# Latent up-projections of the later layers as three products of split parts

**Profiler page.** How to read it: one execution, slowest core, us unless ns; L and a number is a source line. 1 busy time by engine, 2 the same in 40 slices (tenths; PEclk the granted TensorE clock), 3 DMA queues, 4 the chain that set the end, 5 groups by cost and what they waited for, 6 DMA issues and landing times.

```text
span 2035.6 us, 39732 instructions
## 1 busy us (share of the span) xinstructions
PE 1984.1 (97%) x13320; PEld 1799.6 (88%) x13320; DVE 1507.4 (74%) x3594; ACT 1096.2 (54%) x2256; POOL 201.8 (10%) x208
## 2 busy tenths in 40 slices
PE   8999999999999999999999999999999999999998
PEld 7769999999888899999898888988889888899997
DVE  5766697888778788888865577787776557777775
ACT  3243666998444444444564556544446455655444
POOL 0000397665000000000000000000000000000000
PEclk9999999999999999999999999999999999999999
DMA  8344655444765777777645433466664543345552
GB/s 311 127 135 147 228 174 172 142 143 142 264 240 192 244 288 288 282 279 284 210 158 174 157 112 116 162 252 237 223 221 153 177 157 104 118 162 183 184 182 101
DMA packets 109454, 388.23 MB, mean 191 GB/s; under 512 B 12160, under 2 KB 16528, under 8 KB 108304
## 3 DMA queue, kind: packets, MB, share of 16 engines
q1 hardware_dynamic: 95040, 335.40, 48.2%
q10 hardware_dynamic: 14288, 51.25, 7.3%
HBM read 379.76 MB, written 6.82 MB: 190 GB/s over the span
## 4 chain that ended last, share of the span: by engine, by line
PE 76%; DVE 10%; issue 6%; POOL 3%; ACT 2%; DVEq 2%; ACTq 1%; DMA 0%; POOLq 0%
PE bank L822 12%; PE bank L830 12%; PE bank L827 12%; PE bank L872 7%; PE bank L875 7%; PE bank L878 7%; POOL part_lo L1733 3%; PE bank L624 3%; PE bank L940 3%; DVE part_lo L1860 2%; PE bank L779 1%; PE bank L1084 1%; DVE part_lo L2197 1%; PE bank L1040 1%; PE bank L1122 1%
## 5 line engine op out<-in xcount | busy, mean ns | idle before, releaser
L1312 ACT ACTIVATE part_hi<-ring 128x512 fp32r<-128x512 f32 x1096 | 674.5, 628 | 394.3 <-PE bank L827 233.3
L1860 DVE TENSOR_TENSOR part_lo<-ring,part_hi 128x512 fp32r<-128x512 f32 x722 | 479.0, 687 | 172.9 <-ACT part_hi L1312 164.4
L822 PE MATMUL bank<-u_hi,part_hi 128*128 128x256 f32 x1872 | 539.9, 288 | 6.2 <-POOL part_lo L1733 3.4
L830 PE MATMUL bank<-u_hi,part_lo 128*128 128x256 f32 x1872 | 525.4, 281 | 0.0
L827 PE MATMUL bank<-u_lo,part_hi 128*128 128x256 f32 x1872 | 524.1, 280 | 0.0
L822 PEld LDWEIGHTS bank<-u_hi,part_hi 128*128 128x128 f32 x1872 | 351.9, 188 | 16.2 <-POOL part_lo L1733 4.6
L827 PEld LDWEIGHTS bank<-u_lo,part_hi 128*128 128x128 f32 x1872 | 352.3, 188 | 3.0
L830 PEld LDWEIGHTS bank<-u_hi,part_lo 128*128 128x128 f32 x1872 | 354.0, 189 | 0.0
L2197 DVE TENSOR_TENSOR part_lo<-ring,part_hi 128x512 fp32r<-128x512 f32 x300 | 204.2, 688 | 99.4 <-ACT part_hi L1312 93.9
L872 PE MATMUL bank<-part_hi,w_hi 128*128 128x512 f32 x688 | 269.2, 391 | 4.2 <-DVE w_lo L2427 2.4
L875 PE MATMUL bank<-part_hi,w_lo 128*128 128x512 f32 x688 | 268.0, 390 | 0.0
(11 more groups left out here) (296 smaller groups left out, 2916.7 us busy)
## 6 DMA issues: line engine op xcount, KB each, us to landing
ring<-stream_dram SPq DMA_DIRECT2D x606, 512.0 KB, 3.4
arena<-ada_dram ACTq DMA_DIRECT2D x96, 512.0 KB, 4.5
acts_kept<-act SPq DMA_DIRECT2D x32, 128.0 KB, 3.6
arena<-acts_kept SPq DMA_DIRECT2D x4, 1024.0 KB, 5.6
xT<-x_dram SPq DMA_DIRECT2D x4, 256.0 KB, 5.6
arena<-mem_dram SPq DMA_DIRECT2D x1, 1024.0 KB, 9.3
arena<-keys_dram SPq DMA_DIRECT2D x1, 1024.0 KB, 7.6
x_kept<-xT SPq DMA_DIRECT2D x1, 1024.0 KB, 10.1
```

Source lines behind the costliest of these rows:

```text
L822: m = pe.matmul(o, hi, u(cc), start=first, stop=False)
L830: m = pe.matmul(o, lo, u(cc), start=False, stop=last)
L1312: act.activation(part_hi[:, h % 4, 0:width], ring[:, n % RING, (h % 2) * width:(h % 2 + 1) * width], ACT.Copy).then_inc(hi_ready, 1)
L1860: v.tensor_tensor(part_lo[:, h % 4, :], ring[:, n % RING, (h % 2) * 512:(h % 2 + 1) * 512], part_hi[:, h % 4, :], ALU.subtract).then_inc(l ...
```

**Timings so far.**

| | before |
| --- | --- |
| median of three runs | 2037.74 us |
| the profiled execution's own time | 2037.45 us |
| its span | 2035.6 us |
| TensorE matmul busy | 1984.1 us (97%) |
| VectorE busy | 1507.4 us (74%) |
| ScalarE busy | 1096.2 us (54%) |
| GpSimd busy | 201.8 us (10%) |
| granted TensorE clock, mean | 0.995 |

**Reference program.**

```python
proj = u @ w_in[l]
fox_qkv, fox_f, mla_ql, mla_kvl, mla_kr, sb_qkv, gate_logit = jnp.split(proj, SPLIT_POINTS, axis=-1)
...
cq = rms_norm_2(mla_ql, g_mla_q[l])                      # 256 tokens x 384
q = to_heads(cq @ w_mla_uq[l], MLA_HEADS)                # 384 -> 8 heads x (64 + 32)
q_nope = q[..., :MLA_NOPE]
q_rope = apply_rope(q[..., MLA_NOPE:], cos[:, None], sin[:, None])
ckv = rms_norm_2(mla_kvl, g_mla_kv[l])                   # 256 tokens x 256
kv = to_heads(ckv @ w_mla_ukv[l], MLA_HEADS)             # 256 -> 8 heads x (64 + 64)
k_nope, mla_v = kv[..., :MLA_NOPE], kv[..., MLA_NOPE:]
```

**Change tried.** The latents after their norms are split by ScalarE (`latent_hi`) and VectorE (`latent_lo`), at fixed steps of the projections ahead. The up-projection weights become 12 more pieces in the sequence of split halves: eight of 384 columns (one query tile each), two of 512 (two key tiles each) and two of 512 (one chunk of values each). TensorE makes every product of the up-projections as three of split parts. ScalarE splits the first four pieces behind the projections ahead, and one of the other eight ahead of each of the eight query evictions.

```diff
@@ -72,15 +72,22 @@
     int(x) for x in np.cumsum([0, W_IN_QK, 2, 2, 2, 2, PEER_Q, 8]))
 U_QL, U_KVL, U_FKR, U_FQK, U_FV, U_SQK, U_SV, U_END = (int(x) for x in np.cumsum([0, 3, 2, 1, 8, 4, 8, 4]))
 U_SIDE = U_FQK + 2
-LH_IN, LH_GATE, LH_WO, LH_OUT, LH_FFN, L_HALVES = (
-    int(x) for x in np.cumsum([0, 2 * U_END, 48, 24, 16, 6 * FT]))
+LH_IN, LH_UQ, LH_UK, LH_UV, LH_GATE, LH_WO, LH_OUT, LH_FFN, L_HALVES = (
+    int(x) for x in np.cumsum([0, 2 * U_END, 8, 2, 2, 48, 24, 16, 6 * FT]))
 assert all(h % 4 == 0 for h in (PQ_HALVES, PEER_HALVES, LH_GATE, LH_WO, LH_OUT, LH_FFN, L_HALVES))
 
 
-def slot_of_half(h):
+def place_of_half(h):
+
     if h >= LH_GATE:
-        return L_GATE + (h - LH_GATE) // 2
-    return h // 2 if h // 2 < U_FKR else h // 2 + L_FQK - U_FQK
+        return L_GATE + (h - LH_GATE) // 2, (h % 2) * 512, 512
+    if h >= LH_UV:
+        return L_UV + h - LH_UV, 0, 512
+    if h >= LH_UK:
+        return L_UK + h - LH_UK, 0, 512
+    if h >= LH_UQ:
+        return L_UQ + (h - LH_UQ) // 2, (h % 2) * 384, 384
+    return (h // 2 if h // 2 < U_FKR else h // 2 + L_FQK - U_FQK), (h % 2) * 512, 512
 
 
...
         y_lo = nc.alloc_sbuf_tensor_at("y_lo", [P, 12, S], F32R, offset=arena_at + 4 * kr_at)
         m_hi = nc.alloc_sbuf_tensor_at("m_hi", [P, DC, S], F32R, offset=arena_at + 4 * fqk_at)
         m_lo = nc.alloc_sbuf_tensor_at("m_lo", [P, DC, S], F32R, offset=arena_at + 4 * sqk_at)
+        latent_hi = nc.alloc_sbuf_tensor_at("latent_hi", [P, 5, S], F32R, offset=arena_at + 4 * latent_hi_at)
+        latent_lo = nc.alloc_sbuf_tensor_at("latent_lo", [P, 5, S], F32R, offset=arena_at + 4 * latent_at)
         FW = S + 2
         f_hi = nc.alloc_sbuf_tensor_at("f_hi", [P, DC, FW], F32R, offset=arena_at + 4 * gates_at)
...
@@ -1032,26 +1030,43 @@
                 for j in range(8):
                     project(U_SQK + j, LT_SQK + j)
                 project_tokens(U_SV, LT_SV)
-                pe.wait_ge(cq_ready, l + 1)
+                pe.wait_ge(latent_low, l * 2 + 2)
+
+                def latent_tile(h, col, t, chunks, src, begins):
+
+                    b = free_bank(T_LAYER + t, tiles)
+                    pe.wait_ge(lo_ready, before + (h + 1))
+                    for c in range(chunks):
+                        w = slice(col + c * P, col + (c + 1) * P)
+                        hi, lo = part_hi[:, h % 4, w], part_lo[:, h % 4, w]
+                        m = pe.matmul(b[:, 0:S], hi, latent_hi[:, src + c, :], start=c == 0, stop=False)
+                        if c == 0 and begins[0]:
+                            m.then_inc(slot_begun, 1)
+                        m = pe.matmul(b[:, 0:S], hi, latent_lo[:, src + c, :], start=False, stop=False)
+                        if c == 0 and begins[1]:
+                            m.then_inc(half_begun, 1)
+                        m = pe.matmul(b[:, 0:S], lo, latent_hi[:, src + c, :], start=False, stop=c == chunks - 1)
+                    m.then_inc(tile_full, 1)
+
                 for j in range(8):
-                    w = slot(S_LAYER + L_UQ + j // 2, uses)
-                    b = free_bank(T_LAYER + LT_UQ + j, tiles)
-                    for c in range(3):
-                        m = pe.matmul(b[:, 0:S], w[:, ((j % 2) * 3 + c) * P:((j % 2) * 3 + c + 1) * P], qlT[:, c, :],
-                                      start=c == 0, stop=c == 2)
-                        if c == 0 and j % 2 == 0:
+                    latent_tile(LH_UQ + j, 0, LT_UQ + j, 3, 0, (j % 2 == 0, True))
+                for j in range(4):
+                    latent_tile(LH_UK + j // 2, (j % 2) * 2 * P, LT_UK + j, 2, 3, (j % 2 == 0, j % 2 == 0))
+                pe.wait_ge(tile_out, tiles + (T_LAYER + LT_UV))
+                for c in range(2):
+                    h = LH_UV + c
+                    pe.wait_ge(lo_ready, before + (h + 1))
+                    hi, lo = part_hi[:, h % 4, :], part_lo[:, h % 4, :]
+                    for tt in range(2):
+                        o, rows = bank[(T_LAYER + LT_UV + tt) % 2][:, :], slice(tt * P, (tt + 1) * P)
+                        m = pe.matmul(o, latent_hi[:, 3 + c, rows], hi, start=c == 0, stop=False)
+                        if tt == 0:
                             m.then_inc(slot_begun, 1)
-                    m.then_inc(tile_full, 1)
-                for j in range(4):
-                    w = slot(S_LAYER + L_UK + j // 2, uses)
-                    b = free_bank(T_LAYER + LT_UK + j, tiles)
-                    for c in range(2):
-                        m = pe.matmul(b[:, 0:S], w[:, ((j % 2) * 2 + c) * P:((j % 2) * 2 + c + 1) * P], kvlT[:, c, :],
-                                      start=c == 0, stop=c == 1)
-                        if c == 0 and j % 2 == 0:
-                            m.then_inc(slot_begun, 1)
-                    m.then_inc(tile_full, 1)
-                tokens_major(S_LAYER + L_UV, T_LAYER + LT_UV, kvlT, 2, 1, 512, uses, tiles)
+                        m = pe.matmul(o, latent_lo[:, 3 + c, rows], hi, start=False, stop=False)
+                        if tt == 0:
+                            m.then_inc(half_begun, 1)
+                        m = pe.matmul(o, latent_hi[:, 3 + c, rows], lo, start=False, stop=c == 1)
+                m.then_inc(tile_full, 2)
                 pe.wait_ge(rows_set, l + 1)
                 pe.wait_ge(cum_moved, l * 16 + 16)
...
@@ -1304,12 +1319,13 @@
             for c in range(DC):
                 act.wait_ge(mix_taken, c + 1)
                 square(sq[:, c, :], xT[:, c, :]).then_inc(p_sq, 1)
-            def split_half(n, h, uses, before, width=512):
+            def split_half(n, h, uses, before, at=None, width=512):
 
                 act.wait_ge(loaded[n % RING], (uses + (n // RING + 1)) * 16)
                 if not isinstance(before, int) or before + h >= 4:
                     act.wait_ge(half_begun, before + (h - 2))
-                act.activation(part_hi[:, h % 4, 0:width], ring[:, n % RING, (h % 2) * width:(h % 2 + 1) * width],
+                at = (h % 2) * width if at is None else at
+                act.activation(part_hi[:, h % 4, 0:width], ring[:, n % RING, at:at + width],
                                ACT.Copy).then_inc(hi_ready, 1)
 
...
@@ -1506,7 +1522,8 @@
                     if h // 2 == U_FKR:
                         forget_and_rotary_high(h)
                         return
-                    split_half(S_LAYER + slot_of_half(h), h, uses, l * L_HALVES + PEER_HALVES)
+                    n, at, width = place_of_half(h)
+                    split_half(S_LAYER + n, h, uses, l * L_HALVES + PEER_HALVES, at, width)
 
                 done, step, at, last = (y_bank, y_step, 0, NKEY) if l == 0 else (d_bank, d_step, 3 * (l - 1), l * FT)
...
@@ -1555,11 +1572,9 @@
                             ev(LT_SV + tt, s_v[:, tt, :], width=512)
 
                 for k in range(1, U_END + 1):
-                    if k < U_END - 1:
-                        weight_high(2 * k + 2)
+                    weight_high(2 * k + 2)
                     evict_slot(k - 1)
-                    if k < U_END - 1:
-                        weight_high(2 * k + 3)
+                    weight_high(2 * k + 3)
                     if k == U_SIDE:
                         act.wait_ge(latent_sum, l + 1)
                         square_root(root[:, 0:S], bank[2][:, 0:S], 1.0 / 384)
@@ -1568,6 +1583,12 @@
                     if k == U_SIDE + 9:
                         act.wait_ge(cum_ready, l + 1)
                         act.dma_start(fk[HD:HD + 1, :, :], ncum[0:8, 1, :]).then_inc(cum_moved, 16)
+                    if k == U_SIDE + 6:
+                        act.wait_ge(cq_ready, l * 2 + 1)
+                        act.activation(latent_hi[:, 0:3, :], qlT, ACT.Copy).then_inc(latent_high, 1)
+                    if k == U_SIDE + 11:
+                        act.wait_ge(cq_ready, l * 2 + 2)
+                        act.activation(latent_hi[:, 3:5, :], kvlT, ACT.Copy).then_inc(latent_high, 1)
                     if k == U_SIDE + 4:
                         act.activation(fb[0:8, 1, :], fb[0:8, 0, :], ACT.Abs)
                         act.drain()
@@ -1575,10 +1596,13 @@
                         act.drain()
                         act.activation(fb[0:8, 3, :], fb[0:8, 2, :], ACT.Ln, bias=1.0).then_inc(f_ready, 1)
                 for j in range(4):
+                    weight_high(LH_UQ + 4 + j)
                     ev_heads(LT_UQ + j, [lq[0:HD, 2 * j + i, :] for i in range(2)], MLA_SCALE)
                 for j in range(2):
+                    weight_high(LH_UQ + 8 + j)
                     ev(LT_UQ + 4 + j, act2[:, j, :], scale=MLA_SCALE)
                 for j in range(2):
+                    weight_high(LH_UQ + 10 + j)
                     ev(LT_UQ + 6 + j, wgt2[:, j, :], scale=MLA_SCALE)
                 for j in range(4):
...
@@ -2194,17 +2218,17 @@
                         v.tensor_tensor(rotary_columns(part_lo, h), rotary_weights(h), rotary_columns(part_hi, h),
```

(31 more changed lines are left out.)

**Effect.** Change in run time: +0.31%.

The change makes the kernel slightly slower, by 0.3%: 2046.9 us against 2040.65 us for the kernel before, both medians of seven runs, a ratio of 1.0031 with a 95% interval of [1.0021, 1.0041].

A forecast was written before the change was run, and what follows sets the result against it. It took TensorE's pace to bound the up-projections before, and a ring of ScalarE's split, eviction and TensorE's next tile after. Scores 2 us later per layer, 4 us in all, gave 2042 us, 8 in 10 between 2037 and 2047.

The forecast's parts named there:

- Three split products instead of a plain one: Latent up-projections on TensorE: three take 0.35 us against 0.43 us, saving some 3 us per layer if TensorE stayed the bound.
- the sum: Forecast tile starts added through the up-projection stage: scores start near 20.9 us, 2 us later per layer, 4 us in all.
- The ring of split, eviction and next tile: Up-projection query tiles: split waits for next tile, eviction for split, later tile for eviction; 1.83 us per tile, before 1.29.
- The splits of the latents and the first four pieces: Ahead of the up-projections: they fall where ScalarE sits idle 0.78 us per half, so cost no time.
- The length of a round: 64-row query tiles: 0.5 us to begin the split, about 0.45 split, 0.77 eviction, 0.1 return; 1.83 us per tile.
- The stretch from a tile's first product to the split: Query tiles, TensorE to ScalarE: the split begins 0.5 us after the tile does (1104.00 to 1104.50).
- The split of 384 columns: ScalarE's copy of one query weight piece: about 0.45 us, where 512 columns take 0.63 us.
- The return to TensorE: From the end of ScalarE's eviction to TensorE's next tile: 0.1 us.
- The rounds of the plain tiles: Up-projection tiles with plain 0.38 us evictions and 512-column splits: 1.55 us per tile.
- the terms as listed: Parts of one plain-tile round: 0.5 us to begin the split, 0.63 split, 0.38 eviction, 0.1 return to TensorE.
- A time within 0.3% of before: Whole kernel: the outcome of almost no change, chance 0.62, beside slower 0.30 and faster 0.08.
- The other side: Up-projections: ScalarE turns around faster, waits hide behind a tile's 1.06 us, 6 us saved, kernel 2032 us; faster given 0.08.

**Why the prediction was right, and where its sum was too small.**

The main cause of the outcome: in the latent up-projections ScalarE's copy of a weight piece waits for a part buffer that TensorE frees only by beginning the next tile, and the eviction of the finished tile (ScalarE's copy of it out of its PSUM bank) stands behind that copy, while TensorE, which has two banks to write tiles into, waits for that eviction. This ring, 1.97 us a round for the tiles evicted in two halves of 64 rows, replaces a pace of 1.3 us that TensorE had set, and makes each of the two stages 2.9 us longer. With only the order of copy and eviction exchanged, the stage took 16.5 us instead of 21.7 us, and the kernel 2035.99 us against 2040.19 us for the kernel before (ratio 0.998, interval [0.9971, 0.999]), so that the changed products did bring a gain.

Point by point:

- Three split products instead of a plain one save time on TensorE: right. Products start every 0.12 us, three in 0.36 us, against 0.43 us for a plain one. In the kernel after only the values kept any of it, 0.6 us per layer; with the order exchanged the stage is 2.4 us shorter than before, where the sum put 3 us on the products alone.
- The ring of split, eviction and next tile sets the pace: right, and the runs show it three ways. The order exchanged: 21.7 to 16.5 us. The copies cut to two columns, so that ScalarE's work goes and the wait stays: a round of 1.65 us and a stage of 18.7 us, about the 18.8 us of before. Four of the eight copies given buffers of their own, so that their wait goes and the order stays: 1.21 us per tile while they last, a stage of 18.75 us. No run tried a third bank, which might also open the ring.
- The splits of the latents and the first four pieces lie off the path: right. The projections that now contain them took 88.69 us up to the stage's start, against 88.73 us before.
- The length of a round was the step mis-sized: 1.83 us forecast, 1.97 us measured. The stretch from a tile's first product to the split was put at 0.5 us and took 0.59 us: the second product releases the split, and behind a wait it starts 0.22 us after the first, where the forecast took its 0.5 us from a stream of products 0.12 us apart. The split of 384 columns was put at 0.45 us, and the eviction behind it began 0.55 us after the split's start. The return to TensorE, put at 0.1 us from rows that do not show it, took 0.06 us. The rounds of the plain tiles (one eviction of 128 rows, 0.38 us) were put at 1.55 us and measured 1.55 and 1.56 us; the terms as listed would have made 1.61 us, but the eviction began 0.53 us after the start of a split that lasts 0.63 us. The round between the two kinds took 1.70 us. The stage came to 21.7 us where the sum had 20.9 us: of these 0.8 us, 0.4 us had built up by the sixth query tile, 0.2 us more by the first key tile, and 0.2 us over the key tiles and values.
- The forecast of 2042 us was 4.9 us under the 2046.9 us measured. Of that, 2.9 us is the kernel before itself, which took 2040.65 us over all seven of its runs where 2037.74 us was the base of the sum, and 1.6 us is the 0.8 us that each stage was under-estimated by; the rest is not explained. The change alone was forecast to cost 4 us and cost 6.25 us. The time lies 0.1 us inside the upper end of the range, 2047 us; that it fell inside was luck.
- A time within 0.3% of before was given a chance of 0.62, and a slower one 0.30; the measured ratio, 1.0031, is a hair beyond 0.3%, with an interval of [1.0021, 1.0041] that holds both sides.
- The other side, a ring hidden behind 1.06 us of products and a kernel of 2032 us, did not come: even with the order exchanged, and ScalarE never idle between those tiles, a 64-row tile takes 1.21 us.

Why the finished tile could not be emptied meanwhile: in this stage ScalarE's instructions started in the order in which they stand in the program, in every trace here, and in the kernel after with idle time ahead of the copy and none between it and the eviction. The Trainium skill (PSUM — Partial Sum Buffer, section "Engine vs sequencer instructions") states that the queues of ScalarE, VectorE and GpSimd are strictly first in, first out; the trace agrees, with 0.56 to 0.66 us of idleness in front of each of the eight copies that wait, while behind seven of them the tile to be emptied was complete before that idleness began.

**What to carry to other kernels.**

When an engine both refills a buffer and drains a result, put the drain first wherever the refill waits for the consumer's next step: a refill that waits may stand behind a drain, but a drain behind such a refill closes a ring when the consumer's next step needs that drain, and here neither engine was then full. The sign of it was two engines idle in the same round, each waiting for the other. Count such a round by its latencies from start to start, not by the busy time of an engine: here ScalarE was busy 13.7 of 21.7 us, which looked like 8 us to spare.

**What the runs showed of the hardware.**

- In the kernel after, after a wait, TensorE's second product started 0.19 and 0.22 us after the first (1118.15 to 1118.34, 1121.04 to 1121.26), and the first is shown with 0.36 and 0.39 us, where products in a stream start 0.12 us apart and are shown with 0.28 us. The granted clock was 1.00 in the stage. The 0.10 us more between the two products is as large as the 0.09 us by which the split was released later than forecast.
- ScalarE's copies took 0.63 us for 512 columns, 0.52 us for 384 and 0.20 us for 2: about 0.84 ns per column (0.43 us over 510 columns) and a fixed part of about 0.2 us. The Trainium skill (ScalarE: Activation LUTs, section "What ACT_TABLE_LOAD costs") gives 186 ns and 0.833 ns per element for an ACTIVATE whose scale and bias are immediates, which makes an estimate of 0.51 us for 384 columns; the trace agrees, with 0.52 us.
- A plain float32 product of 256 columns cost 0.43 us of TensorE's time (24 of them took 10.44 us), and one in the type fp32r 0.12 us, so three of the latter were still cheaper by 0.07 us.
